# Hybrid decoder trunk, two layers: the short convolution on VectorE, ScalarE and GpSimd instead of TensorE, and squares added on GpSimd ahead of the mean

**Profile.** How to read it: one execution, slowest core, us unless ns; L and a number is a source line. 1 busy time by engine, 2 the same in 40 slices (tenths; PEclk the granted TensorE clock), 3 DMA queues, 4 the chain that set the end, 5 groups by cost and what they waited for, 6 DMA issues and landing times.

```text
span 3010.2 us, 44078 instructions; the slowest of 8 cores (2970.6 to 3010.2 us)
## 1 busy us (share of the span) xinstructions
PE 2837.6 (94%) x13188; PEld 1274.8 (42%) x13188; DVE 1888.7 (63%) x2712; ACT 1330.5 (44%) x2683; POOL 704.3 (23%) x912
## 2 busy tenths in 40 slices
PE   5999968999999999999989998799999999999998
PEld 2444433434444444444434444344444444444443
DVE  3666656575756657675664745676666758576664
ACT  2444445443444434444433433564454545454442
POOL 0000013231322213132221310142232314132231
PEclk8999979999999999999999999899999999999999
DMA  7679668585675748566574546244554646464643
GB/s 161 101 111 133 102 128 169 163 213 163 173 215 153 209 152 226 168 175 210 159 195 153 197 156 183 71 158 145 194 189 148 198 146 207 137 212 144 200 166 119
DMA packets 122324, 496.68 MB, mean 165 GB/s; under 512 B 11776, under 2 KB 11904, under 8 KB 120320
## 3 DMA queue, kind: packets, MB, share of 16 engines
q1 hardware_dynamic: 102752, 378.77, 39.3%
q0 software_dynamic: 19344, 115.09, 20.1%
HBM read 514.51 MB, written 77.99 MB: 197 GB/s over the span
## 4 chain that ended last, share of the span: by engine, by line
PE 77%; DMA 11%; DVE 5%; issue 4%; ACT 2%; POOL 0%; SPq 0%; DVEq 0%; ACTq 0%; POOLq 0%
PE ps L711 29%; PE ps L728 20%; PE ps L609 16%; PE ps L671 7%; DMA big<-sA 4%; DMA big<-sU 3%; PE ps L542 2%; DVE big L1130 2%; DMA big<-sO 2%; DMA xb<-xT 2%; PE ps L631 1%; DVE xb L1025 1%; DMA big<-tw 1%; ACT big L882 1%; DVE h L1025 1%
## 5 line engine op out<-in xcount | busy, mean ns | idle before, releaser
L711 PE MATMUL ps<-h,big 128*128 128x512 bf16 x5632 | 1260.0, 382 | 54.7 <-DMA big<-sU 24.6
L1130 DVE SCALAR_TENSOR_TENSOR big<-ps,prm_sb,big 128x511 f32<-128x511 f32 (+1 forms) x1408 | 967.8, 744 | 351.9 <-ACT big L882 350.7
L711 PEld LDWEIGHTS ps<-h,big 128*128 128x128 bf16 x5632 | 548.8, 98 | 748.0 <-issue 108.4
L609 PE MATMUL ps<-h,big 128*128 128x512 bf16 x2560 | 595.7, 387 | 37.4 <-DVE h L1025 17.2
L728 PE MATMUL ps<-big 128*128 128x512 bf16 x2816 | 628.4, 379 | 2.5 <-POOL big L449 2.5
L882 ACT ACTIVATE big<-ps,prm_sb 128x512 f32<-128x512 f32 x704 | 477.7, 684 | 1.2
L449 POOL TENSOR_TENSOR big<-big 128x512 bf16<-128x512 f32 x352 | 461.6, 1313 | 16.1 <-ACT big L887 15.6
L728 PEld LDWEIGHTS ps<-big 128*128 128x128 bf16 x2816 | 275.5, 98 | 335.5 <-issue 4.0
L609 PEld LDWEIGHTS ps<-h,big 128*128 128x128 bf16 x2560 | 253.3, 99 | 362.6 <-issue 77.4
L480 POOL TENSOR_TENSOR big<-big,fx 128x4 f32<-128x4 f32 x352 | 110.0, 312 | 1257.1 <-DVE big L1130 1256.9
L881 ACT ACTIVATE hal<-ps 128x2 f32<-128x2 f32 x704 | 121.0, 172 | 591.3 <-PE ps L711 535.2
(11 more groups left out here) (77 smaller groups left out, 1308.3 us busy)
## 6 DMA issues: line engine op xcount, KB each, us to landing
big<-sU SPq DMA_DIRECT2D x352, 512.0 KB, 3.9
big<-sD SPq DMA_DIRECT2D x128, 704.0 KB, 4.2
big<-sA SPq DMA_DIRECT2D x80, 512.0 KB, 6.4
big<-sO SPq DMA_DIRECT2D x64, 512.0 KB, 4.5
sU<-wU POOLq DMA_DIRECT2D x22, 1024.0 KB, 16.6
xb<-xT SPq DMA_DIRECT2D x9, 2048.0 KB, 30.8
xM<-xb POOLq DMA_DIRECT2D x8, 2048.0 KB, 12.6
xb<-xM POOLq DMA_DIRECT2D x8, 2048.0 KB, 11.6
```

Source lines behind the costliest of these rows:

```text
L609: mm = nc.tensor.matmul(ps[:, b + s, :], lhsT=W[:, c, s * 128:(s + 1) * 128], rhs=hb[:, c, :], start=c == 0, stop=c == NCH - 1)
L711: mm = nc.tensor.matmul(ps[:, j % 2 * 2 + s, :], lhsT=W[:, c, s * 128:(s + 1) * 128], rhs=h[1][:, c, :], start=c == 0, stop=c == NCH - 1)
L1130: nc.vector.scalar_tensor_tensor(out=a[:, s, 2 - k:T], in0=ps[:, b + s, 0:T - 2 + k], scalar=pcol(l * PL + P_CFW + 6 * j + 3 * s + k), in1 ...
```

**Starting point.**

| | before |
|---|---|
| time, median of 3 runs (lowest to highest) | 2992.69 us (2983.39 to 2993.08) |
| the profiled execution: its time / its span | 3011.27 us / 3010.2 us |
| TensorE matmul busy, matmuls | 2837.6 us (94%), 13188 |
| VectorE busy, instructions | 1888.7 us (63%), 2712 |
| ScalarE busy, instructions | 1330.5 us (44%), 2683 |
| GpSimd busy, instructions | 704.3 us (23%), 912 |
| granted TensorE clock, mean of the span | 0.977 of full speed |
| chain of work that ended last | PE 77%, DMA 11%, DVE 5%, issue 4%, ACT 2% |

**Task.**

```python
D_MODEL = 1024; BATCH = 8; SEQ = 4096; DEPTH = 2
D_CONF = 512; D_SC = 512; CONF_KERNEL = 31; SC_KERNEL = 3; FFN_KERNEL = 3; D_FF = 2816

def rmsnorm(x, g):
    y = x * rsqrt(mean(x * x, axis=-1, keepdims=True) + EPS)
    return y * g

def token_mixer(h, ...):
    u = einsum("bsd,de->bse", h, w_in) + b_in
    a_val, a_gate, g_b, g_c, v_sc = split(u, ...)
    a = a_val * sigmoid(a_gate)
    a = causal_dwconv(a, conv_a_w) + conv_a_b
    a = silu(layernorm(a, ln_a_g, ln_a_b))
    s = g_b * causal_dwconv(g_c * v_sc, conv_b_w)
    return einsum("bse,ed->bsd", concatenate([a, s]), w_out)

def conv_ffn(h, w_up, conv_f_w, w_down):
    u = causal_dwconv(einsum("bsd,df->bsf", h, w_up), conv_f_w)
    gate, val = split(u, 2)
    return einsum("bsf,fd->bsd", silu(gate) * val, w_down)

for l in range(DEPTH):
    x = x + token_mixer(rmsnorm(x, mix_norm_g[l]), ...)
    x = x + conv_ffn(rmsnorm(x, ffn_norm_g[l]), ...)
return rmsnorm(x, final_norm_g)
```

**Patch.** The short convolution leaves TensorE: ScalarE makes the last tap (`first_short`), VectorE adds two taps (`short_taps`), GpSimd multiplies by the gate (`short_gate`). For 39 of the 40 RMSNorms GpSimd adds the squares, four chunks at a time (`add_squares`), and TensorE averages each of the two sums with one matmul. The casts are of one unit of weights (512 or 704 KB) instead of two, at other places in GpSimd's program, with eight semaphores in turn; x, and the taps of the long convolution, are moved in pieces. In the first pass squares and statistics of the next tile come one pair earlier for ScalarE, and VectorE applies the norm in three pieces, with the first ahead of the products. The second tile's load no longer waits for weights.

```diff
...
+A_AFTER = [6, 7, 8, 10, 11, 12, 14, 15, 16, 18]
...
-            sp.wait_ge(s_resA[2], 16)
...
+            def cast(n):
+                name, l, u = CASTS[n]
...
+                    r = (l * NF + u) * 128
+                    dst, src = sU[r:r + 128, :], wU[r:r + 128, :]
...
+                if n >= NCAST:
+                    pool.wait_ge(s_cast[n % NCAST], 16 * (n // NCAST))
+                pool.dma_start(out=dst, in_=src).then_inc(s_cast[n % NCAST], 16)
...
+            def add_squares(kind, n, hf):
+                k = SQ0[kind, n] + 4 * hf
+                m = 6 * (SUM[kind, n] - 1) + 3 * hf
+                a = var_t if kind == "n1" and n < NT else tmp[hf]
+                if kind == "n2" and hf == 0:
+                    l, i = n // NT, n % NT
+                    pool.wait_ge(s_s, 8 * NT if l == 1 else 4 * (NT + (i - 1 if i > 1 else 0)))
+                for c in (1, 2, 3):
+                    pool.wait_ge(s_sq, k + c + 1)
+                    if m + c > 1:
+                        pool.wait_ge(s_add, m + c - 1)
+                    nc.gpsimd.tensor_tensor(out=a[:] if c < 3 else sq[:, 3, :], in0=sq[:, 0, :] if c == 1 else a[:],
+                                            in1=sq[:, c, :], op=ALU.add).then_inc(s_add, 1)
...
-            PACE = [0, 0, 2, 2, 5, 8, 11, 13, 14]
+            FIRST = [(), (2, 2, 1), (1, 0, 0), (2, 2, 2), (2, 2, 1), (2, 2, 1), (2, 2, 1), (1, 1, 1)]
+            BESIDE = [(1, 4, 7, 10, 13, 16, 19), (0, 2, 4, 8, 12, 16, 20)] + [(2, 6, 10, 14, 18)] * 6
...
+            def short_gate(gA, j):
+                pool.wait_ge(s_c2, 8 * gA + 2 * j + 2)
+                pool.wait_ge(s_gb, 4 * gA + j // 2 * 2 + 2)
+                i = gA % NT
+                nc.gpsimd.tensor_tensor(out=sT[:, j, i * T:(i + 1) * T], in0=tmp[j][:], in1=gbt[:, j % 2, :],
+                                        op=ALU.mult).then_inc(s_s, 1)
+            add_squares("n1", 1, 0)
+            add_squares("n1", 1, 1)
             for i in range(1, NT):
+                for j in range(4):
+                    short_gate(i - 1, j)
                 pool.wait_ge(s_ain, 20 * i)
-                for pc in first[PACE[i]:PACE[i + 1]]:
-                    cast(*pc)
+                for k in range(3):
+                    if k > 0 and i + 1 < NT:
+                        add_squares("n1", i + 1, k - 1)
+                    for _ in range(FIRST[i][k]):
+                        cast(next(begun))
+                    if i == 2:
+                        load_taps(0, k)
                 if i == 2:
-                    pool.dma_start(out=tws, in_=tw_d[0:128, :].rearrange("p (m n) -> p m n", n=32)).then_inc(s_tw, 16)
-            pool.wait_ge(s_ain, 20 * NT)
-            for pc in first[PACE[NT]:]:
-                cast(*pc)
+                    load_taps(0, 3)
+            for j in range(4):
+                short_gate(NT - 1, j)
...
+                if l == 0:
+                    pool.wait_ge(s_bev, 16)
+                    cast(next(begun))
                 for j in range(4):
                     ln_scale(l * NT, j)
+                if l == 0:
+                    cast(next(begun))
+                add_squares("n2", l * NT, 0)
+                add_squares("n2", l * NT, 1)
...
-                        if i > 0 and j == (1 if l == 0 else 6):
-                            store_x(g - 1)
-                        if j == 9 and i > 0 and g + 1 < L * NT:
-                            load_x(g + 1)
+                        if i > 0 and j in ((1, 3) if l == 0 else (5, 7)):
+                            store_x(g - 1, 0 if j in (1, 5) else 1)
+                        if j in (10, 13) and i > 0 and g + 1 < L * NT:
+                            load_x(g + 1, (j - 10) // 3)
                         if i == 0 and 16 <= j <= 19:
                             ln_scale(g + 1, j - 16)
-                        if l == 0 and j % (4 if i == 0 else 7) == 1 and second:
-                            pool.wait_ge(s_up, 2 * p)
-                            cast(*second.pop(0))
+                        if l == 0 and i > 0:
+                            for u in (8, 9):
+                                if j == A_AFTER[u] + 1:
+                                    short_gate(NT + i - 1, 2 * u - 16)
+                                    short_gate(NT + i - 1, 2 * u - 15)
+                        if l == 0 and j in BESIDE[i]:
+                            if p > 0:
+                                pool.wait_ge(s_up, 2 * p)
+                            cast(next(begun))
...
+                        add_squares("n2", g + 1, 0)
+                        add_squares("n2", g + 1, 1)
+                    if g == 0:
+                        cast(next(begun))
+                    add_squares("n1", NT + g, 0)
+                    if g == 0:
+                        cast(next(begun))
                     if i + 2 < NT:
                         for j in range(4):
                             ln_scale(g + 2, j)
+                    add_squares("n1", NT + g, 1)
...
-            def stat(kind, n, c):
-                k = SQ0[kind, n] + c
+            def stat(kind, n, hf):
                 bank = 7 if kind == "n1" else 6
-                if c == 0 and kind == "n1" and n > 0:
+                if hf == 0 and kind == "n1" and n > 0:
                     pe.wait_ge(s_t1, CHAIN["n1", n - 1] + 1)
-                if c == 0 and kind == "n2" and n > 0:
+                if hf == 0 and kind == "n2" and n > 0:
                     pe.wait_ge(s_t1, CHAIN["n2", n - 1] + 1)
-                if c == 0 and kind == "n1" and n >= NT and n % NT == 0:
+                if hf == 0 and kind == "n1" and n >= NT and n % NT == 0:
                     pe.wait_ge(s_var, n - NT + 1)
-                if c == 0 and kind == "n2" and n % NT == 0:
+                if hf == 0 and kind == "n2" and n % NT == 0:
                     pe.wait_ge(s_ls, 4 * n + 4)
-                pe.wait_ge(s_sq, k + 1)
-                nc.tensor.matmul(ps[:, bank, :], lhsT=ones1024[:], rhs=sq[:, k % 4, :],
-                                 start=c == 0, stop=c == NCH - 1).then_inc(s_sqc, 1)
+                if kind == "n1" and n == 0:
+                    for c in range(4):
+                        pe.wait_ge(s_sq, 4 * hf + c + 1)
+                        mm = nc.tensor.matmul(ps[:, bank, :], lhsT=ones1024[:], rhs=sq[:, c, :], start=hf == 0 and c == 0,
+                                              stop=hf == 1 and c == 3)
+                    mm.then_inc(s_st, 1)
+                    return
+                pe.wait_ge(s_add, 6 * SUM[kind, n] + 3 * hf - 3)
+                nc.tensor.matmul(ps[:, bank, :], lhsT=ones1024[:], rhs=sq[:, 3, :], start=hf == 0,
+                                 stop=hf == 1).then_inc(s_st, 1)
...
+            def left(gA, u, s):
+                if u < 4:
+                    pe.wait_ge(s_ua, 4 * gA + u + 1)
+                elif u >= 8:
+                    pe.wait_ge(s_gb, 4 * gA + 2 * (u - 8) + 2 - s)
+                elif s == 1:
+                    pe.wait_ge(s_idv, 4 * gA + u - 3)
+                else:
+                    pe.wait_ge(s_cx, 4 * gA + u - 3)
...
+                    if woven and u == 0 and i + 2 < NT:
+                        pe.wait_ge(s_ls, 4 * (i + 3))
+                    elif woven and u == 0:
+                        pe.wait_ge(s_r2, 8 * (i + 2))
+                    elif woven:
+                        left(gA, u - 1, s)
+                    elif u >= 3:
+                        left(gA, u - 3, s)
+                    elif gA == 0:
+                        pe.wait_ge(s_cst, 7)
+                    elif gA < NT:
+                        left(gA - 1, u + 7, s)
+                    elif u == 1:
+                        left(gA - 1, 9, s)
                     else:
-                        pe.wait_ge(s_cx, 4 * gA + step(u) - 6)
+                        pe.wait_ge(s_r1, 8 * NT)
...
-            def short_conv(gA, j0):
-                l, i = gA // NT, gA % NT
-                if l == 0:
-                    pe.wait_ge(s_resB, 16)
-                    W = resB
-                else:
-                    W = slot("B", 1, i, 0)
-                b = pair(gA, 9 + j0)
-                if b == 4 and NT <= gA < 2 * NT - 1:
-                    pe.wait_ge(s_gb, 4 * gA + j0 + 2)
-                elif j0 == 0:
-                    pe.wait_ge(s_cx, 4 * gA + 3)
-                else:
-                    pe.wait_ge(s_gb, 4 * gA + 2)
-                for j in (j0, j0 + 1):
-                    pe.wait_ge(s_cx, 4 * gA + j + 1)
-                    for kt in range(3):
-                        mm = nc.tensor.matmul(ps[:, b + j % 2, :], lhsT=W[:, (j * 3 + kt) * 128:(j * 3 + kt + 1) * 128],
-                                              rhs=cx[:, j, kt:kt + T], start=kt == 0, stop=kt == 2)
-                    mm.then_inc(s_cvb, 1)
...
                     part(oc, 0, False, True)
-                    if oc >= 3:
-                        stat("n2", g, oc - 3)
+                stat("n2", g, 0)
...
```

(155 more changed lines are left out.)

115 lines of the change are left out of this document (32 added, 83 removed).

**Predicted.** The prediction took TensorE to bound the kernel where the change acts. Its sum was 2992.7 - 91.6 (matmuls) + 16 (late sums) - 10 (smaller casts) = 2907 us; it predicted 2908 us, 8 times in 10 between 2870 and 2955.

**After the run.** Faster: a run takes 3.0% less time than it did.

The ratio of the changed kernel's time to the time before is 0.9697 (95% interval 0.9624 to 0.977): of 2992.7 us that is 2902 us, 91 us less (69 to 113). Two of its executions took 2891.60 us, the profiled one, and 2906.61 us; on this chip a die at times runs a whole execution at a lower clock, and such executions are in no ratio here.

What follows compares the result with a forecast made beforehand.

Steps and rivals of the forecast that it cites:

- nearly all on the path: Whole kernel: 426 matmuls leave TensorE, at 0.215 us each 91.6 us, nearly all of it saved from the kernel's time.
- one stretch in which TensorE was busy throughout: First pass, 160 to 260 us: TensorE busy throughout, 465 matmuls in 100.00 us, so 0.215 us for one matmul.
- The term for the transfers: TensorE's waits of 24.6 and 15.4 us for weights beside the casts: smaller casts may give back 10 us, an estimate.
- 16 us foreseen for four places: Head of each layer, between layers, end: six GpSimd sums in a row fall some 4 us behind the squares, 16 us back.
- most of the 39 sums would come 3 us late, 117 us: Strongest opposite case: GpSimd's sums late for TensorE, 117 us lost, time near 3018 us; slower by over 0.3% had chance 0.07.

**Why the prediction was right, and which of its terms were wrong.**

The main cause of the 91 us is the time of the 426 matmuls that left TensorE. With them put back and all else as changed, the kernel lost 58 us of the gain (by two ratios, give or take some 23). The prediction had 91.6 us for them, at 0.215 us for one, nearly all on the path. That holds where TensorE bounds: in the layer-0 tiles 186 matmuls cost 41.3 us when put back (40.0 by the count), in the layer-1 tiles 90 cost 20.3 us (19.4).

"Nearly all on the path" failed in the first pass. 138 matmuls, 29.7 us, left it. A wait of 13.8 us left it too, which the prediction's sum did not have: before, the load of the second tile's x stood behind weights, and TensorE waited until it had landed; in the changed kernel the load is issued at 3.91 instead of 27.27 us and the wait is gone. No run puts that load back alone; the kernel before with only the new transfers kept the old load and a wait of 11.6 to 14.4 us. Of these 43.5 us the pass gave 10.4, so 33 us were lost in it. TensorE's waits for h, the input of its matmuls, grew from 7.7 to 28.8 us, and the granted clock from 60 to 320 us fell from 0.97 to 0.95. The prediction took the pass from one stretch in which TensorE was busy throughout, and asked of GpSimd only whether it would finish in time, not what it does to VectorE while it works. GpSimd's gating product runs while VectorE scales the next tile's h. The trace of the changed kernel, two engines at the end of one tile (start us, us, engine, line):

```profile
183.77 2.08 DVE L1063 SCALAR_TENSOR_TENSOR h<-xb,prm_sb,rstd 128x512 bf16<-128x512 f32 x3 [0.17 <-DVE rstd L1038]
...
187.86 2.75 POOL L442 TENSOR_TENSOR sT<-tmp,gbt 128x512 bf16<-128x512 f32 x2 [13.71 <-ACT gbt L880]
187.94 3.87 DVE L1063 SCALAR_TENSOR_TENSOR h<-xb,prm_sb,rstd 128x512 bf16<-128x512 f32 x3
...
191.96 0.38 PE L667 MATMUL ps<-h,big 128*128 128x512 bf16 x1 [0.29 <-DVE h L1063]
```

Three scalings take 2.08 us alone and 3.87 us beside two products; TensorE then waits for h at the head of the next tile. With the product cut to 16 of 512 columns the pass took 328.2 us instead of 352.8. That is more than the 16 us of waits that went (25.4 to 9.2, from 30 us on): the granted clock rose with them, from 0.95 to 0.99 between 60 and 320 us. Both also explain why the 138 matmuls, put back, cost only 3.1 us: half of them filled the waits, and the clock rose to 0.99 there too.

The Trainium skill, page "SBUF — State Buffer", section "Who interferes with whom", states that a VectorE instruction with two inputs in SBUF contends with a GpSimd instruction that reads SBUF. This trace agrees: in the first pass the scaling, with x and the root in SBUF, goes from a median of 747 ns before to as much as 1722 ns. The taps of the MLP, with one input in PSUM, took 742 ns against 744 before, though GpSimd was busy for 394 us more. The trace also shows who pays: above, the products had started before the scalings. In a layer-0 tile, where the second of two scalings started 0.1 us ahead of a product of the MLP, the scalings kept their 0.74 us and the product took 1.78 us instead of a median of 1.27; the four taps behind them kept theirs too. On the slowest core of the kernel before, all 28 meetings of a scaling and such a product went this way, and no scaling took more than 0.75 us:

```profile
568.69 1.41 DVE L1063 SCALAR_TENSOR_TENSOR h<-xb,prm_sb,rstd 128x512 bf16<-128x512 f32 x2
...
569.45 1.78 POOL L474 TENSOR_TENSOR big<-big 128x512 bf16<-128x512 f32 x1
...
570.01 2.71 DVE L1181 SCALAR_TENSOR_TENSOR big<-ps,prm_sb,big 128x511 f32<-128x511 f32 x4
```

The term for the transfers was mis-sized the other way. The prediction gave smaller casts 10 us back, as an estimate, of 40 us of waits for weights. The new transfers alone, in the kernel before, made it 29 us faster by the ratio (18 to 40), 36.2 us in the layer-0 tiles; with the old transfers in the changed kernel these tiles took 34.2 us longer in the median of the cores, and the kernel 55 us by the ratios. On the slowest core of the latter TensorE waited 51.2 us for weights in these tiles, against 3.8 us in the changed kernel. A DMA view shows what the waits were: transfers in 30 us of one layer-0 tile (KB each, median us from issue to landing), before, 817 to 847 us, with a cast issued at 817.93 and x at 823.39 us:

```profile
big<-sU SPq DMA_DIRECT2D x5, 512.0 KB, 13.0
xb<-xT POOLq DMA_DIRECT2D x1, 2048.0 KB, 21.0
big<-sA SPq DMA_DIRECT2D x3, 512.0 KB, 15.0
sU<-wU POOLq DMA_DIRECT2D x1, 1024.0 KB, 12.2
```

and after, 776 to 806 us, with half of x and a cast issued at 777.24 and 778.07 us, and again at 797.96 and 801.43 us:

```profile
big<-sU SPq DMA_DIRECT2D x6, 512.0 KB, 8.9
xb<-xT POOLq DMA_DIRECT2D x2, 1024.0 KB, 9.5
big<-sA SPq DMA_DIRECT2D x3, 512.0 KB, 5.2
sU<-wU POOLq DMA_DIRECT2D x2, 512.0 KB, 11.9
```

A pair of up projections is 16 matmuls, 3.4 us at 0.215 us, and the ring has five slots, so by an estimate from these numbers a landing of 13 to 15 us uses up nearly all of the 17 us that can be stored ahead, and one of 5 to 9 us does not. Which part did it, the size of the casts or their meeting with x, stays open: with x whole again and the casts small, the kernel was no slower by its ratio (0.9643). The Trainium skill, page "DMA: Bandwidth & Descriptors", section "SWDGE vs HWDGE vs iDMA", has DMAs of GpSimd and of SyncE run on the same 16 engines; the trace fits this, in that weights from SyncE took 13 to 15 us beside GpSimd's, against medians of 3.9 us (up projection) and 6.4 us (input projection) over the span.

The other terms held. Inside a tile GpSimd's sums were in time: TensorE waited for them four times in all, 12.2 us, at most 3.2 us each, against 16 us foreseen for four places; that most of the 39 sums would come 3 us late, 117 us, did not happen. Between the layers the stage became 2.9 us longer.

So the forecast of 2908 us was that near 2902 us by luck: errors of opposite sign cancelled. In the first pass 33 us were lost that the sum did not have. Against them stood the 13.8 us of the earlier load, which it did not have either, and 19 us or more beyond the 10 foreseen from the transfers (29 or 34 less 10).

**What to carry to other kernels.**

Price work that leaves the bounding engine by the stage. That the engine was busy throughout a stage is not enough: the first pass was, in all of a stretch of 100 us, and still gave only 10.4 us for 29.7 us of matmuls and a wait of 13.8 us. Ask of each stage which engine makes what the bounding engine needs next, and whether the moved work holds that engine up. When work moves to GpSimd, look for the instructions of VectorE that run beside it with two inputs in SBUF and are needed soon, and at which of the two starts first. Put a line of the diff that only starts a load earlier into the sum as well. Waits for a transfer that stand beside other large transfers are a term of the sum of their own, sized by the waits that the trace shows.

**What the runs showed of the hardware that was not expected.**

A product of GpSimd of 1.25 us beside VectorE's scaling raised the mean of one scaling in the first pass from 746 to 1081 ns, and nearly removing the overlap gave 24.6 us in a stage of 352.8 us. Where the scaling had started first, it kept its 0.74 us and the product took 1.78 us. Beside a cast of 1 MB and a load of 2 MB, started 5.5 us apart, 512 KB of weights took 13 to 15 us to land, where the medians over the span are 3.9 and 6.4 us. With 138 more matmuls in the first pass its granted clock was 0.99 instead of 0.95, and they cost 3.1 us instead of 29.7.
